# Reordering the mixing layers of a hybrid decoder trunk: index columns and top-k first, the long convolution in two pieces, the memory attention per token tile

## The edit

Nothing is added to or taken from the computation. The projections of `U` that hold the index columns (items 6, 7, 4, and then 5) come ahead of the columns for conv and scan, and the weights are loaded in that order (`ORDER`). The index heads are rotated by themselves, the index scores are interleaved with the projections, and VectorE takes the top-k before both convolutions. Attention logits stand between the two halves of `z`; the attention's softmax and values come ahead of the scan's matmuls. The long convolution is done as 16 taps ahead of the softmax and 15 taps behind it. The memory's keys and values have tiles of their own (`score`, `abias`), so the memory's rows are loaded by ScalarE's queue. The memory attention takes one token tile after the other: normalise, project, transpose, logits, values, output. ScalarE's first rounding of feed-forward weights stands ahead of the memory softmax's exponentials instead of behind them.

```diff
+ORDER = (6, 7, 4, 5, 0, 1, 2, 3) + tuple(range(8, 16))
+A_U, A_INDEX, A_QK, A_XBC, A_SIG = 6, (13, 14, 15, 16, 18, 19, 21, 22), 17, (20, 23, 24, 25), 27
+A_SEG, A_KV, A_MQ = 35, 49, (56, 58)
+TAPS_FIRST = 16
...
+        MT = HT
+        kt_, vt_ = score, abias
...
+            def tile_pair(at):
+                bank = a_bank()
+                for j, tile in enumerate((at, at + 1)):
+                    item = tile // 3
+                    view = k_tiles(arrived(item), WIDE)
+                    f = (tile % 3) * P
+                    last = accumulate(bank[:, j * SEQ:(j + 1) * SEQ],
+                                      [(view[:, k, f:f + P], HT[:, k, :]) for k in range(KT)])
+                last.then_inc(*a_full.up())
+                for tile in (at, at + 1):
+                    released[ORDER.index(tile // 3)] = a_full, na[0]
+            def u_item(item, tt):
+                tokens_by(a_bank()[:, 0:width], HT, view, tt).then_inc(*a_full.up())
+                released[ORDER.index(item)] = a_full, na[0]
+            def index_scores(tt, pair):
+                keys = P * (tt + 1)
+                bank = a_bank()
+                r = slice(HD * (pair % 2), HD * (pair % 2) + HD)
+                for j in range(2):
+                    last = pe.matmul(bank[:, j * SEQ:j * SEQ + keys],
+                                     qiT[r, index_head(pair, j) // 2, tt * P:(tt + 1) * P],
+                                     kiT[r, 0:keys], start=True, stop=True)
+                last.then_inc(*a_full.up())
...
+            for item in (6, 7, 4):
+                for tt in range(NT):
+                    u_item(item, tt)
+            pe.wait_ge(*rope_ready(L, 1))
+            transposes([0, 1, 2, 3], lambda c, tt: U[:, tt, U_QI + c * P:U_QI + (c + 1) * P])
+            transposes([0], lambda c, tt: kk[:, tt, :])
+            index_group = na[0]
+            u_item(5, 0)
+            pe.wait_ge(*a_free(L, index_group))
+            for pair in range(4):
+                index_scores(0, pair)
+            u_item(5, 1)
+            for pair in range(2):
+                index_scores(1, pair)
+            tile_pair(0)
+            for pair in range(2, 4):
+                index_scores(1, pair)
+            for at in (2, 4, 6):
+                tile_pair(at)
+            pe.wait_ge(*a_ready(L, 1))
+            bank = v_bank()
+            for tt in range(NT):
+                pe.matmul(bank[:, tt * 16:tt * 16 + 8], tri[:, :], dts[:, 4, tt, :], start=True, stop=True)
+                last = pe.matmul(bank[:, tt * 16 + 8:tt * 16 + 16], ones[:, :], dts[:, 4, tt, :],
+                                 start=True, stop=True)
+            last.then_inc(*v_full.up())
+            for at in (8, 10):
+                tile_pair(at)
+            pe.wait_ge(*rope_ready(L, 2))
+            transposes([0, 1, 2, 3], lambda c, tt: U[:, tt, c * P:(c + 1) * P])
+            qk_group = na[0]
+            z_half(0)
+            pe.wait_ge(*a_free(L, qk_group))
+            for tt in range(NT):
+                att_logits(tt, qkT[:, 0:2, :], qkT[:, 2:4, :], P * (tt + 1))
+            z_half(1)
...
+            pe.wait_ge(*p_ready(L, 1))
+            p_transposes(0, 1)
+            a_taken()
+            weighted_values(1, lambda s, h: U[:, s, U_V + h * HD:U_V + (h + 1) * HD])
+            pe.wait_ge(*p_ready(L, 2))
+            p_transposes(1, 2)
+            a_taken()
+            weighted_values(2, lambda s, h: U[:, s, U_V + h * HD:U_V + (h + 1) * HD])
+            for tt in range(NT):
+                pe.wait_ge(*m_ready(L, tt + 1))
+                bank = v_bank()
+                for h in range(SSD_H):
+                    last = pe.matmul(bank[:, h * SSD_P:(h + 1) * SSD_P], LM[:, tt, h, :],
+                                     xd[:, tt, h * SSD_P:(h + 1) * SSD_P], start=True, stop=True)
+                last.then_inc(*v_full.up())
+            pe.wait_ge(*xdd_ready(L, 1))
+            pe.wait_ge(*a_free(L, b_group))
+            bank = a_bank()
+            for g in range(2):
+                last = pe.matmul(bank[:, g * SEQ:(g + 1) * SEQ], btok[:, g, :], xdd[:, g * SEQ:(g + 1) * SEQ],
+                                 start=True, stop=True)
+            last.then_inc(*a_full.up())
+            a_taken()
             bank = v_bank()
+            for g in range(2):
+                last = pe.matmul(bank[:, g * SEQ:(g + 1) * SEQ], XC[:, 6 + g, P:2 * P], st[:, g, :],
+                                 start=True, stop=True)
             last.then_inc(*v_full.up())
+            pe.wait_ge(*mem_ready(L, NT))
+            transposes(list(range(KT)), lambda c, tt: H[:, tt, c * P:(c + 1) * P])
+            pe.wait_ge(*conv_acc(L, 1))
+            accumulate(v_bank()[:, 0:SEQ], [(ones[:, :], cacc[:, j, :]) for j in range(2)]).then_inc(*v_full.up())
+            a_taken()
...
+            mem_kv(0)
+            pe.wait_ge(*conv_centred(L, 1))
+            accumulate(a_bank()[:, 0:SEQ], [(ones[:, :], ctmp[:, j, :]) for j in range(2)]).then_inc(*a_full.up())
+            mem_kv(1)
...
+            def queries(tt):
+                tokens_by(a_bank()[:, 0:D_ATT], HT, wq, tt).then_inc(*a_full.up())
+            def turn_queries(tt):
+                bank = a_bank()
+                for c in range(2):
+                    last = pe.transpose(bank[:, c * P:(c + 1) * P], mq[:, tt, c * P:(c + 1) * P], ident[:, :])
+                last.then_inc(*a_full.up())
...
+            normed_transposes(1, 0)
+            a_taken()
+            queries(0)
+            q_group = na[0]
+            normed_transposes(1, 1)
+            pe.wait_ge(*a_free(L, q_group))
+            turn_queries(0)
+            qt_group = na[0]
+            pe.wait_ge(*v_free(L, nv[0]))
+            queries(1)
+            q_group = na[0]
+            pe.wait_ge(*a_free(L, qt_group))
+            att_logits(0, mqT, KTm, SEQ)
+            pe.wait_ge(*a_free(L, q_group))
+            turn_queries(1)
+            a_taken()
+            att_logits(1, mqT, KTm, SEQ)
+            pe.wait_ge(*p_ready(L, NT + 1))
+            p_transposes(0, 2)
+            a_taken()
+            mem_values(0)
+            o_group = na[0]
+            pe.wait_ge(*p_ready(L, NT + 2))
+            p_transposes(1, 2)
+            pt_group = na[0]
+            pe.wait_ge(*a_free(L, o_group))
+            project(0)
+            pe.wait_ge(*a_free(L, pt_group))
+            mem_values(1)
+            a_taken()
+            project(1)
...
+            for at in (0, 2):
+                copy_group(qiT[:, at:at + 2, :], pair_of(group()))
+            copy_group(kiT[:, :], group()[:, 0:SEQ])
+            c0, width = take_u(5)
+            copy_group(U[:, 0, c0:c0 + width], group()[:, 0:width])
+            for n in range(4):
+                take_scores(n)
+            copy_group(U[:, 1, c0:c0 + width], group()[:, 0:width])
+            for n in range(4, 6):
+                take_scores(n)
+            copy_group(XR[:, 0:2, 3:3 + SEQ], pair_of(group()))
+            for n in range(6, 8):
+                take_scores(n)
             act.wait_ge(*qk_ss(L, 1))
             rstd(2, 16, HD, qk_rstd)
+            for at in range(2, KT, 2):
+                copy_group(XR[:, at:at + 2, 3:3 + SEQ], pair_of(group()))
+            copy_group(hpad[:, :, CONV_W - 1:], pair_of(group()))
+            act.activation(ctmp[:, :, :], pair_of(group()), ACT.Sigmoid).then_inc(*a_free.up())
+            for at in (0, 2):
+                copy_group(qkT[:, at:at + 2, :], pair_of(group()))
+            for at in range(0, KT, 2):
+                act.wait_ge(*xbc_conv(L, at // 2 + 1))
+                act.activation(XC[:, at:at + 2, :], XC[:, at:at + 2, :], ACT.Silu).then_inc(*xc_ready.up())
             for tt in range(NT):
                 act.activation(Z[:, tt, :], group()[:, :], ACT.Silu).then_inc(*a_free.up())
...
+            query_rstd(0)
+            take_queries(1)
+            take_turned(1)
+            query_rstd(1)
+            round_gu(first_block(L), 0)
...
+            def rotate(rt, lo, n):
+                heads = U[:, :, lo * HD:(lo + n) * HD].rearrange("p t (h d) -> p t h d", d=HD)
+                x1, x2 = heads[:, :, :, 0:8], heads[:, :, :, 8:16]
+                c_, s_ = (t[:, :, :].unsqueeze(2).to_broadcast([P, NT, n, 8]) for t in (cs_, sn_))
+                for i, (x, y) in enumerate(((x1, c_), (x2, s_), (x2, c_), (x1, s_))):
+                    note(v.tensor_tensor(rt[i][:, :, :, :], x, y, ALU.mult))
+                dve.wait_ge(*dve_step(L, dve_step.count(L)))
+                note(v.tensor_tensor(x1, rt[0][:, :, :, :], rt[1][:, :, :, :], ALU.subtract))
+                return v.tensor_tensor(x2, rt[2][:, :, :, :], rt[3][:, :, :, :], ALU.add)
...
+            dve.wait_ge(*a_free(L, A_U))
+            note(rotate(rt_index, 3 * ATT_H, IDX_H + 1))
+            dve.wait_ge(*dve_step(L, dve_step.count(L)))
+            note(v.tensor_scalar(U[:, :, U_W:U_W + IDX_H], U[:, :, U_W:U_W + IDX_H],
```

(194 more changed lines are left out.)

403 lines of the change are left out of this document (126 added, 277 removed).

## The computation

```python
for i in range(DEPTH):                                   # DEPTH = 2
    h = rms_norm(x, mix_norm_g[i])
    u = h @ w_in[i]                                      # 1024 x 3408
    u_conv, z, xbc, dt_raw, q, k, v, q_idx, k_idx, w_idx = parts(u)
    y_conv = conformer_conv(u_conv, ...)   # GLU, causal conv of width 31 over 256 channels, layer norm, silu, matmul
    y_ssd = ssd_mixer(z, xbc, dt_raw, ...) # conv of width 4, scan in 2 chunks of 128 tokens, 8 heads, * silu(z), norm
    y_att = dsa_attention(q, k, v, q_idx, k_idx, w_idx, cos, sin, ...)
    x = x + concat([y_conv, y_ssd, y_att]) @ w_out[i]
    x = x + memory_cross_attention(rms_norm(x, ...), rms_norm(mem, ...), ...)  # 4 heads of 64, 256 memory rows
    x = x + (dense SwiGLU if i == 0 else top-2-of-8 experts)(rms_norm(x, ...)) # D_FF = 2816

# inside dsa_attention, for each block of 128 queries
score = einsum(w, relu(q_idx . k_idx))                   # 8 index heads
score = where(key <= query, score, -inf)
_, idx = lax.top_k(score, 64)
p = softmax(where(valid, q . k_sel * 64 ** -0.5, -inf))
out = p @ v_sel
```

## Baseline

| | |
|---|---|
| time, median of 3 runs | 1512.68 us (1509.86 to 1513.38) |
| profiled execution | 1509.68 us, span 1507.8 us |
| PE (TensorE matmul) busy | 1398.2 us, 93% |
| DVE (VectorE) busy | 1029.2 us, 68% |
| ACT (ScalarE) busy | 858.2 us, 57% |
| chain that ended last | PE 53%, ACT 4%, DVE 2%, issue 2%, of the span |
| PE busy in 540 to 700 us | 17.07, 17.69, 15.10, 18.54, 16.81, 11.06, 15.61, 15.66 us in eight stretches of 20 us |
| granted clock in the same stretches | 0.90, 0.92, 0.84, 0.99, 0.87, 0.84, 0.76, 0.51 |
| DVE busy in the same stretches | 11.88, 14.21, 16.63, 1.90, 4.36, 10.39, 6.04, 11.30 us |

### Its profile

One profiled execution on the slowest core, in us unless ns is written; L12 is line 12 of the kernel. 1 busy time (PEld: TensorE's weight loads), 2 busy tenths in 40 slices (PEclk: granted clock), 3 DMA queues, 4 the chain that ended last, 5 costly groups with the idle time before them and its releaser, 6 DMA issues.

```text
span 1507.8 us, 22889 instructions
## 1 busy us (share of the span) xinstructions
PE 1398.2 (93%) x8814; PEld 1192.5 (79%) x8814; DVE 1029.2 (68%) x1531; ACT 858.2 (57%) x1289; POOL 32.2 (2%) x70
## 2 busy tenths in 40 slices
PE   7998877999989997967999999999999999999996
PEld 6776556999978665647988888888888888888885
DVE  1867334544533667145888888888888898888887
ACT  3135225434331253143777777777777877777775
POOL 1000000000000000000000000000000000000000
PEclk9999888999999999986999999999999999999999
DMA  9542222354643432203898998999989989899893
GB/s 383 194 158 80 84 84 88 132 203 168 236 184 126 173 118 114 84 17 123 305 392 331 372 393 308 365 358 350 392 324 372 406 297 376 344 372 389 311 363 144
DMA packets 37422, 377.42 MB, mean 250 GB/s; under 512 B 4560, under 2 KB 4832, under 8 KB 7680
## 3 DMA queue, kind: packets, MB, share of 16 engines
q1 hardware_dynamic: 33696, 365.97, 62.7%
q0 software_dynamic: 2960, 10.63, 2.7%
q10 hardware_dynamic: 720, 0.19, 0.1%
HBM read 371.53 MB, written 5.24 MB: 250 GB/s over the span
## 4 chain that ended last, share of the span: by engine, by line
PE 53%; ACT 4%; DVE 2%; issue 2%; DMA 0%; ACTq 0%; POOL 0%; DVEq 0%; POOLq 0%
PE PA L697 11%; PE PA L699 11%; PE PA L698 11%; PE PA L724 6%; PE PA L720 5%; PE PA L721 5%; PE PV L465 2%; ACT FB_R L1003 2%; PE PA L465 1%; PE PV L815 1%; ACT HT_R L1003 0%; PE PV L755 0%; PE PV L772 0%; DMA out_dram<-Z,this_tok 0%; PE PV L791 0%
## 5 line engine op out<-in xcount | busy, mean ns | idle before, releaser
L1374 DVE TENSOR_TENSOR W_R<-W,FB_R 128x2048 fp32r<-128x2048 f32 (+1 forms) x399 | 699.5, 1755 | 129.4 <-ACT FB_R L1003 128.8
L1003 ACT ACTIVATE FB_R<-W 128x2048 fp32r<-128x2048 f32 (+1 forms) x399 | 591.2, 1482 | 7.3 <-PE PV L724 7.3
L697 PE MATMUL PA<-FB_R,HT_R 128*96 128x256 f32 x1408 | 405.6, 288 | 2.9 <-DVE HT_R L1374 2.9
L699 PE MATMUL PA<-FB_R,HT_R 128*96 128x256 f32 x1408 | 395.5, 281 | 0.0
L698 PE MATMUL PA<-W_R,HT_R 128*96 128x256 f32 x1408 | 395.1, 281 | 0.0
L697 PEld LDWEIGHTS PA<-FB_R,HT_R 128*96 128x96 f32 x1408 | 228.9, 163 | 13.7 <-issue 3.0
L698 PEld LDWEIGHTS PA<-W_R,HT_R 128*96 128x96 f32 x1408 | 228.9, 163 | 10.6
L699 PEld LDWEIGHTS PA<-FB_R,HT_R 128*96 128x96 f32 x1408 | 228.4, 162 | 0.0
L720 PE MATMUL PA<-FB_R,U_R 128*96 128x512 f32 (+1 forms) x396 | 156.5, 395 | 8.1 <-ACT U_R L1003 8.1
L721 PE MATMUL PA<-W_R,U_R 128*96 128x512 f32 (+1 forms) x396 | 155.2, 392 | 0.0
L1203 ACT ACTIVATE U<-PA 96x128 f32<-96x128 f32 (+1 forms) x198 | 56.5, 285 | 137.6 <-PE PA L699 137.6
(11 more groups left out here) (296 smaller groups left out, 1494.4 us busy)
## 6 DMA issues: line engine op xcount, KB each, us to landing
W<-wffn_dram SPq DMA_DIRECT2D x200, 1536.0 KB, 8.7
W<-wmix_dram SPq DMA_DIRECT2D x32, 1536.0 KB, 6.6
H<-mem_dram POOLq DMA_DIRECT2D x2, 1024.0 KB, 5.5
X<-x_dram SPq DMA_DIRECT2D x2, 512.0 KB, 4.4
normed_rows<-H POOLq DMA_DIRECT2D x1, 1024.0 KB, 9.8
out_dram<-X POOLq DMA_DIRECT2D x1, 1024.0 KB, 11.5
H<-normed_rows,next_tok POOLq DMA_INDIRECT x8, 11.7
out_dram<-Z,this_tok POOLq DMA_INDIRECT x8, 8.4
```

The lines of the kernel that those rows point to most:

```text
L697: pe.matmul(dst, a_high, b_high, start=start, stop=False, skip_group_check=True)
L699: return pe.matmul(dst, a_low, b_high, start=False, stop=stop, skip_group_check=True)
L1003: return act.activation(dst, src, ACT.Copy, scale=scale)
L1374: return v.tensor_tensor(dst, whole, high, ALU.subtract)
```

## A guess before measuring

TensorE, standing still at joins with VectorE and ScalarE, was taken to bound the mixing parts. 20 us from w_out on plus about 5 ahead of it: 1512.7 - 25 = 1488 us, range 1475 to 1501.

## Measured

The kernel needs nearly the same time, 0.25% less.

The changed kernel takes 1508.9 us (median of 8 runs, 1506.31 to 1509.79) against 1513.07 us of the kernel before on the same chips (1509.83 to 1514.45). The ratio is 0.9975, with a 95% interval of 0.9964 to 0.9986: 4 us faster, where 25 were forecast. The profiled executions happen to have the same span, 1507.8 us before and 1507.9 us after: that of the kernel before took 1509.68 us, less than its lowest time above, and that of the changed kernel 1509.79 us, its highest. So the traces show where time went, but the 4 us between the medians do not show in them.

What follows compares the result with a forecast made beforehand.

Steps and rivals of the forecast that it cites:

- the memory attention: From w_out to the next feed-forward: working by tiles gains about 10 us in each layer, 20 in all.
- the part ahead of w_out: Token attention, scan and convolution before w_out: a gain of 0 to 5 us in each layer, about 5 in the sum.
- The wait that was to go: Attention's values waiting for probabilities behind top-k and scan: 14.2 us in four waits, both layers, to go almost entirely.
- the first join: Ahead of w_out, where attention's values wait for probabilities: 14.2 us, to go almost entirely with top-k under the projections.
- The new wait: Between softmax and scan, behind the long convolution's second piece (about 12 us): TensorE waits about 9 us in each layer.
- the first rotation: Ahead of w_out: a new wait of 3 us for it in each layer.
- a road to a slower kernel: Delayed scan masks hold TensorE over 20 us in each layer, its clock falls, about 1525 us; chance of slower 0.05.
- four overlaps: From w_out on: normalisation under w_out (3 us), query projection beside softmax (4.7), rounding off chain (1.80), output projection under values (2).

## Review

### Why the prediction was wrong

**What failed.** The forecast was 1488 us (1475 to 1501), the time is 1508.9 us. Of the forecast gain of 25 us, 20 were to come from the memory attention and 5 from the part ahead of w_out. With the memory attention put back alone the kernel took 1527.4 us. So the memory attention gave 18.5 us, near the forecast, and the part ahead of w_out lost 14 us instead of gaining 5. The step that failed is the sum ahead of w_out: it won a wait that mostly lay elsewhere, left out what the clock loses behind the new wait, and did not add up in its own terms.

**The main cause** is that ahead of w_out TensorE got a new wait of 5.3 us in each layer, for the scan's masks, which stand on VectorE behind the second piece of the long convolution (15 taps, 11.96 us), and that its clock fell to half in this wait and stayed there while the scan's matmuls ran: in layer 0, 32 of them took 7.09 us instead of 3.68, and three more groups lost another 3.1 us (7.18 us instead of 4.08). Three runs show it. With matmuls without use put into the gap the changed kernel took 1494.6 us, 14.3 less, although the masks came no earlier. The kernel before, filled in the same way, gained 5.9 us (1506.1 us). With the masks moved ahead of the second piece the kernel took 1497.7 us, 11.2 less. A wait of 5.0 us in each layer was still there, now at the transposes of the memory's rows, but less ran at half clock behind it: the stretch from the first projection to w_out took 155.9 us in each layer, instead of 162.8 and 162.6 in the changed kernel, and 156.5 and 155.8 in the kernel before. So the place of this one wait carries the loss ahead of w_out, all of it by the traces and 11.2 of the 14 us by the times, with nearly the same waits in total (13.8 us in layer 0 against 14.1). How many of the 14 us are the clock's is an estimate: 14.3 - 5.9 = 8.4 by the two fillings, which also touch shorter falls of the clock and do not remove all of them.

**The wait that was to go.** The prediction took 14.2 us of waits for probabilities as those of the token attention ahead of w_out. They were four waits, two ahead of w_out and two in the memory attention, on the same line, as a helper records both. In the kernel before:

```profile
161.01 1.11 PE L610 MATMUL PA<-ident,prob 128*128 128x128 f32 x4 [1.04 <-DVE prob L1369]
...
224.25 1.97 PE L610 MATMUL PA<-ident,prob 128*128 128x128 f32 x8 [6.27 <-DVE prob L1369]
...
595.30 1.11 PE L610 MATMUL PA<-ident,prob 128*128 128x128 f32 x4 [0.66 <-DVE prob L1369]
...
656.82 1.97 PE L610 MATMUL PA<-ident,prob 128*128 128x128 f32 x8 [6.27 <-DVE prob L1369]
```

Only 1.04 + 0.66 = 1.7 us could be won at the first join. The longest wait, 6.3 us, stood in the row; looking at where each of the four lies would have told it.

**The sum.** Even as booked, the terms gave no gain: 14.2 us won in both layers, against new waits of 9 + 3 us in each, is a loss of 9.8 us. The forecast gain of 0 to 5 us in each layer has no term behind it.

**The new wait.** It was forecast at 9 us in each layer and measured 5.3; the 3 us forecast for the first rotation did not show as a wait at all. But the wait for the conv branch's last activation (2.7 us in each layer) and the one for the turned probabilities of the first tile (2.1 us) were not foreseen, and neither was it that the waits for the scan's output (3.55 us in each layer) and at the index scores (2.93 us) would go. All waits ahead of w_out together rose in layer 0 from 12.1 us (2.93 + 0.65 + 1.80 + 3.55 + 1.04 + three of about 0.7) to 14.1 us (0.67 + 0.67 + 2.11 + 0.69 + 5.31 + 0.69 + 0.36 + 2.69 + 0.94). If 8.4 us are the clock's, these and the order of the rest carry the other 6 us of both layers; they were not told apart by a run.

**The clock.** The prediction named it as an uncertainty of a few us, and as a road to a slower kernel if the gap grew over 20 us. No such gap was needed: in a wait of 5.3 us, behind small groups of matmuls with gaps of 0.7 and 2.1 us, the granted clock fell from 1.00 to 0.50. The Trainium skill, "TensorE: Matmul & The Clock Gate", HAM oscillation, describes the same pattern with a wait for a transfer: it throttles TensorE, so that the next tile starts cold. The trace agrees for a wait for VectorE, with a clock of 0.50 from 136 to 150 us.

**The memory attention** came out close to its 10 us in each layer: 9 by the times, 5.9 and 8.0 by the traces of the kernels before and after, 8.0 and 8.7 against the trace of the kernel with only the memory attention put back. That the size came out is in part luck, since two of its four overlaps did not come as booked. The second projection does not lie beside the first tile's softmax: the first tile's logits stand behind that projection on TensorE. Moving them ahead of it changed the time by only 1 us (1507.8 us), as ScalarE then copied the first turned probabilities only behind the second tile's exponentials. In the traces the wait for probabilities there only fell from 6.3 to 5.2 us. And while the rounding of weights ahead of the turned probabilities left the chain, a second one of 1.80 us entered it, ahead of the next normalisation (671.83 us in layer 1). What came instead is in part the clock: the query projection took 9.4 us in layer 1 of the kernel before, with a granted clock of 0.50 over 636 to 640 us, and 2 x 3.72 us at a clock of 1.00 after the change. The rest lies in the normalisation under w_out and in what starts a step earlier: from w_out's start to the next part's first matmul layer 1 went from 78.9 to 70.8 us. How the gain splits among these was not told apart by a run.

### What to carry to other kernels

A wait of TensorE can cost its length and, as here, what the clock loses behind it; so ask of each new wait which matmuls come next, and put it where few follow, or give TensorE something to do in it. Work moved off the path of one join must lie somewhere on the moved engine: ask which result now stands behind it in that engine's order. And a wait on a helper's line has to be split by time before it is booked as a gain, since two stages can share the line. Last, write the terms of a sum down and add them: a gain that no term carries is a hope.

### What the runs showed of the hardware

- Added matmuls made the kernel faster: 16 in each layer, 7.6 us of busy time in layer 0 (1.99 + 0.60 + 5.02), cut 14.3 us off the whole.
- Two waits of nearly the same length were followed by stays at half clock of different length, with TensorE at work in both. Behind the wait of 5.3 us the clock was at 0.50 until almost 152 us (0.53 over 150 to 152 us), nearly 14 us after TensorE had begun again with matmuls of 128x64. With the masks moved, transposes of 128x128 and then the sum of the convolution's channels followed a wait of 5.0 us from 142.90 us on, and the clock was at 0.72 over 146 to 148 us and at 1.00 behind that. Whether what runs next or the moment of the wait makes the difference, no run here tells:

```profile
144.00:146.00 2.00, 2.00 (x12) 2.00 (x11) 1.93 (x3) 1.92 (x5) 0.00 (x0) 0.50 0.00 0
146.00:148.00 2.00, 2.00 (x9) 1.60 (x8) 1.97 (x3) 1.44 (x4) 0.00 (x0) 0.72 0.04 8
148.00:150.00 2.00, 2.00 (x8) 1.21 (x7) 1.23 (x2) 0.00 (x0) 0.00 (x0) 1.00 0.00 0
```
